# Prompt tiles 1 to 6 in pairs on one stream of weights, in a hybrid decoder step

## The chip, the core and the metric

The kernel runs on one core of a Trainium2 chip. The metric is the time of one execution in microseconds (us) on the device. The core has a matrix engine (TensorE, PE in the profile; PEld is its weight load), VectorE (DVE), ScalarE (ACT), GpSimd (POOL), SyncE (SP, which here only issues DMAs) and 16 DMA engines that all queues share.

## What is computed

One layer of a decoder for 1024 prompt rows and 8 sample rows, all in float32, model width 1024. For the prompt, cut to what matters (`expert_u` and `expert_v` are `peer_u` and `peer_v`, tables of 16384 rows of 1024):

```python
xn = rms_norm(hp, attn_norm_g)
q_lat, ckv, krope, rq, rk, rv, rg, ga, gb = split(xn @ w_in)
q = rms_norm(q_lat, q_norm_g) @ w_uq
o_lat = attention over all earlier rows (8 heads)
o_ret = retention, a state carried from chunk to chunk of 128 rows (4 heads)
o_a = (o_lat @ w_uv) @ w_oa
o_b = (silu(rg) * group_norm(o_ret)) @ w_ob
hp = hp + (sigmoid(ga) * o_a + sigmoid(gb) * o_b) @ w_out
# experts
q = rms_norm(hp, ffn_norm_g) @ w_q             # 8 heads x 2 x 128
s = q . sub_keys; top 16 of each half; top 16 of their sums   # 128 experts per row
act = gelu(expert_u[eid] . t)
hp = hp + sum over the 128 experts of (g * act) * expert_v[eid]
y = rms_norm(hp, final_norm_g)
```

The sample rows do the same against a paged cache of 4096 positions each and a stored retention state.

## The kernel before

**Tiles.** The prompt is 8 tiles of 128 rows, t = 0 to 7; T = 8 stands for the sample. Each engine's program is written out by hand in the same order and meets the others at semaphores (`Signal`, `Jobs`; a `Jobs` object also hands out PSUM banks in a fixed rotation, `may_fill`, `wait_filled`, `wait_drained`).

**The front of a tile** is a generator per engine (`pe_front`, `act_front`, `dve_front`, `sp_front`) of 64 stages: lat, uq, reto, squares, normed, keys, 8 heads with the halves of the rg and ob blocks among them, oa, gate, merge, out, x2, wq, pqT, top, top, then the next tile's xT and linA, end. linA (the first 2720 columns of `w_in`), uq, rg, ob, oa, gate, out and wq are products with weights that don't fit in SBUF. They are streamed: `loads` lists weight DMAs of two slices of 128 rows by at most 512 columns (0.52 MB), which `sp_blocks` issues on SP into four places (`WSLOTS`), and `pe_block` (L818) multiplies them. A pass over all weights is 43.8 MB: linA 11.1, uq 1.2, rg 4.2, ob 4.2, oa 2.1, gate 8.4, out 4.2, wq 8.4.

**Sharing.** For some blocks tile t multiplies the weights with the next tile's x as well (L827) and keeps the result in a place of the key and value arrays that is still free (`SHARED`, `homes`, `act_keep`): rg and gate for tile 2; linA, rg and half of gate for tile 4; linA for tile 6 and for the sample. Then these blocks aren't streamed for that tile. In all 339.6 MB of weights are streamed.

**The experts** of tile t run beside the front of tile t+1. `pool_gathers` (L723) gathers, with one indirect DMA each, 128 rows of 4 KB of `peer_u` and then of `peer_v` into a ring of nine rows' places (`RING`), the v row 20 steps (`LAG`) behind the u row of the same expert. VectorE multiplies a u row with `px` (the tile's normed x, copied by `dve_commit`) and sums (L2136). A v row is added with its coefficient either by VectorE into `xr` (L2162) or by TensorE, as two matmuls of a diagonal made by ACT (L2242) into PSUM (L1185). `on_pe` says which: 636 of 1024 v rows are on TensorE.

`beside` weaves the two: after each stage of the front every engine takes so many turns of its `experts` generator, a turn being two steps (two u rows and two v rows). For tiles 1 to 7 it is 64 turns in 64 stages, one each; the sample has 74 turns in 114 stages (`SAMPLE_SHARES`), of which 35 stand beside 65 stages of its paged attention.

**Search.** During wq, pqT, top, xT and linA VectorE finds the top 16 (`choose`, and the steps at L1665 to L1945) and writes `pe_id`, the list of the experts; the next gathers wait for it (`chosen`).

Of the kernel before, what the change touches and what calls it, by code (L numbers as in the profile page):

```python
# [19 lines left out]
ds = bass.ds  # L20
# [43 lines left out]
class Jobs:  # L64


    def __init__(self, filled, drained, order, banks, blocks, before=None):
        self.filled, self.drained, self.banks, self.before, self.blocks = filled, drained, banks, before, blocks
        self.at, self.fills, self.total, fills = {}, {}, 0, 0
        for t, name, n in order:  # L70
            for i in (range(n) if isinstance(n, int) else n):
                at = self.at.setdefault((t, name), {})
                at[len(at) if isinstance(n, int) else i] = self.total
                self.fills.setdefault((t, name), {})[len(at) - 1 if isinstance(n, int) else i] = fills
                self.total += 1
                fills += 0 if name in blocks else 1

    def bank(self, t, name, i=0):
        return self.banks[self.at[t, name][i] % len(self.banks)]

    def may_fill(self, pe, t, name, i=0):
        j = self.at[t, name][i]
        if self.before is not None and j < len(self.banks):
            pe.wait_ge(self.before.drained, self.before.total)
        if j >= len(self.banks):
            pe.wait_ge(self.drained, j + 1 - len(self.banks))
# [10 lines left out]
def program(nc, a, out, const):  # L97
# [41 lines left out]
    def first(n):  # L139
        return range(count[n])  # L140

    SHARED = {2: {"rg": first("rg"), "gate": first("gate")},
              4: {"linA": first("linA"), "rg": first("rg"), "gate": range(2)},
              6: {"linA": first("linA")},
              T: {"linA": first("linA")}}

    def shared(t, name, i):
        return i in SHARED.get(t, {}).get(name, ())

    def whole(t):  # L150
        return all(shared(t, name, i) for name in ("linA", "rg", "gate") for i in first(name))

    x_loaded = [t for t in range(T + 1) if not whole(t)]
    norm_order = []
    for t in range(T + 1):
        norm_order += [("next", t + 1)] if t > 0 and t not in SHARED and t + 1 in SHARED else []
        norm_order += [("own", t)] if t in x_loaded else []
    kept = {}
    for t in SHARED:
        for name in ("linA", "rg", "gate"):  # L160
            for i in SHARED[t].get(name, ()):
                kept[t, name, i] = len(kept)

    loads, load_at = [], {}
    order = [(0, "linA")]
    for t in range(T + 1):
        order += [(t, name) for name in ("uq", "rg", "ob", "oa", "gate", "out", "wq")]
        order += [(t + 1, "linA")] if t < T else []
    for t, part in order:
        for i, (name, w, c, wd) in enumerate(b for b in stream if b[0] == part):  # L170
            if shared(t, name, i):
                continue
# [10 lines left out]
    with ExitStack() as ctx:  # L183
# [29 lines left out]
        pages_reg = sb("pages_reg", NB * NPAGES, I32)  # L213
# [10 lines left out]
        def value_place(j):  # L224
            return value[:, j, :]

        homes = {2: {"linA": [key_place(3, 0), key_place(3, 1), key_place(4, 0), key_place(4, 1), value_place(4), value_place(3)],
                     "rg": [key_place(5, 0), key_place(5, 1)],
                     "gate": [key_place(6, 0), key_place(6, 1), key_place(7, 0), key_place(7, 1)]},
                 4: {"linA": [value_place(4), key_place(5, 0), key_place(5, 1), key_place(6, 0), key_place(6, 1), value_place(5)],  # L230
                     "rg": [key_place(7, 0), key_place(7, 1)],
                     "gate": [value_place(6), value_place(7)]},
                 6: {"linA": [key_place(6, 0), key_place(6, 1), key_place(7, 0), key_place(7, 1), value_place(6), value_place(7)]},
                 T: {"linA": [KV[96:96 + NB, D + i * BW:D + (i + 1) * BW] for i in range(NA)]}}
        next_x = {2: key_t[:, :, 2 * P:3 * P], 4: key_t[:, :, 4 * P:5 * P], 6: key_t[:, :, 5 * P:6 * P],
                  T: KV[96:96 + NB, 0:D].rearrange("p (k d) -> p k d", k=KC)}

# [6 lines left out]
        pe_id = [sb(f"pe_id{i}", P, U32) for i in range(2)]  # L244
        pg = [sb(f"pg{i}", P) for i in range(2)]
# [18 lines left out]
        t2, oret = wide[:, 0:D], wide[:, D:2 * D]  # L264
        qb = sb("qb", NH * HD)
# [9 lines left out]
        ssq = sb("ssq", 2 * PH)  # L275
        rstd_q = sb("rstd_q", 2 * PH)
        sv = sb("sv", 2 * PH * TOPK)
        si = sb("si", 2 * PH * TOPK, U32)
        sif = sb("sif", 2 * PH * TOPK)
        ts_ = sb("ts_", P)  # L280
        tp = sb("tp", P, U32)
        tq = sb("tq", P, U32)
        tf = sb("tf", P)
        i0, i1 = sb("i0", P), sb("i1", P)
        gs = sb("gs", 2 * PH)

# [34 lines left out]
        p_id = pe_id[T % 2][:, 0:PH]  # L321
# [19 lines left out]
        def prob_groups(t):  # L341
# [2054 lines left out]
```

## Time and profile before

| what | us |
|---|---|
| median of 3 runs | 4175.75 |
| runs, lowest to highest | 4164.13 to 4177.3 |
| span of the profiled execution | 4170.0 |

The profile is of one execution. Its page has the busy time of each engine, the DMA queues with their packets, and the costliest groups of instructions; the trace behind it can be asked for windows (busy time of each engine, the TensorE clock that was granted as a share of 2.4 GHz, the mean busy share of the DMA engines and the rate in GB/s), for one line of the code, and for instructions in order of time. One float32 matmul shows as two records. A busy share of the DMA engines of 1.00 or a little above means that they always have a packet under way.

### The profile page before, as it was taken

To read this page: it belongs to the slowest core of one execution; us is meant where nothing else is said; L and a number is where in the kernel's file an instruction comes from. 1 tells how busy PE (TensorE), PEld (TensorE's weight loads), DVE (VectorE), ACT (ScalarE), POOL (GpSimd) and SP (SyncE) were. 2 spreads that over 40 slices of the span, in tenths; PEclk is the share of its full clock that TensorE was granted. 3 is DMA by queue.
4 is the path that set the end of the run, shared out by engine and by line. 5 is a ranking of instruction groups with operands and counts; after the bars stand their busy time and mean duration, and the time that the engine had idled before them with its cause. 6 is when DMAs were issued, how large, how long until landed. Compare 5 with 4: busy or idle time off the path is not lost.

```text
span 4170.0 us, 39232 instructions
## 1 busy us (share of the span) xinstructions
PE 3270.2 (78%) x11253; PEld 1605.8 (39%) x11253; DVE 2704.6 (65%) x6214; ACT 739.7 (18%) x2273; POOL 2494.4 (60%) x2069
## 2 busy tenths in 40 slices
PE   7877877767888877867988777877898777799854
PEld 3334333332344332423444333433353323466532
DVE  2156568766876578766876577657875686655544
ACT  2112111220112111211121022202131120211111
POOL 0005766777666767776666667666667675544452
PEclk9998999988999999889989999999999997899976
DMA  5668999999999999999999999999999999999996
GB/s 184 219 225 301 402 391 400 353 403 381 398 372 376 403 395 343 365 402 402 384 369 398 402 371 364 382 402 398 390 389 398 397 349 346 327 320 323 327 387 232
DMA packets 580362, 1498.19 MB, mean 359 GB/s; under 512 B 90506, under 2 KB 147475, under 8 KB 580147
## 3 DMA queue, kind: packets, MB, share of 16 engines
q0 software_dynamic: 297216, 1082.26, 67.8%
q1 hardware_dynamic: 242850, 401.10, 26.7%
q10 hardware_dynamic: 40082, 12.32, 1.2%
q8 instruction: 92, 1.51, 0.1%
q14 instruction: 122, 1.00, 0.1%
HBM read 1485.33 MB, written 10.13 MB: 359 GB/s over the span
## 4 chain that ended last, share of the span: by engine, by line
PE 35%; DMA 24%; POOL 16%; issue 11%; DVE 10%; ACT 3%; another core or an unknown queue 1%; ACTq 0%; SPq 0%; DVEq 0%; POOLq 0%
POOL rows L723 15%; DMA rows<-in_peer_v_dram,pe_id 14%; PE PS L1185 12%; PE PS L818 11%; DMA rows<-in_peer_u_dram,pe_id 4%; PE PS L1102 3%; DVE rows L2136 3%; PE PS L827 2%; DMA wbuf<-in_w_in_dram 2%; DMA wbuf<-in_peer_w_q_dram 2%; DMA wbuf<-in_w_out_dram 2%; PE PS L783 1%; DVE xr L2162 1%; PE PS L963 1%
## 5 line engine op out<-in xcount | busy, mean ns | idle before, releaser
L723 POOL DMA_INDIRECT rows<-in_peer_u_dram,pe_id x1024 | 1241.3, 1212 | 919.7 <-PE PS L1185 308.9
L1185 PE MATMUL PS<-rows,diags 128*128 128x512 f32 x2544 | 1357.0, 666 | 457.4 <-DMA rows<-in_peer_v_dram,pe_id 394.8
L723 POOL DMA_INDIRECT rows<-in_peer_v_dram,pe_id x1024 | 1233.8, 1205 | 697.0 <-DVE dots L2136 379.1
L2136 DVE CUSTOM_DVE_ANT_0 rows<-rows,px 128x1024 f32<-128x1024 f32 x1024 | 1242.2, 1223 | 503.0 <-DMA rows<-in_peer_u_dram,pe_id 477.7
L1185 PEld LDWEIGHTS PS<-rows,diags 128*128 128x128 f32 x2544 | 490.8, 208 | 1105.4 <-issue 987.6
L818 PE MATMUL PS<-wbuf,xt 128*128 128x512 f32 (+1 forms) x1696 | 781.1, 597 | 81.4 <-DMA wbuf<-in_w_in_dram 38.3
L2162 DVE SCALAR_TENSOR_TENSOR xr<-rows,gcoef,xr 128x1024 f32<-128x1024 f32 x388 | 498.4, 1285 | 158.9 <-issue 146.5
L818 PEld LDWEIGHTS PS<-wbuf,xt 128*128 128x128 f32 x1696 | 322.1, 197 | 510.4 <-issue 364.2
L818 PE MATMUL PS<-wbuf,wide 128*128 128x512 f32 (+1 forms) x736 | 344.8, 610 | 37.4 <-ACT wide L1292 15.2
L2242 ACT ACTIVATE diags<-ident,gcoef 128x128 f32<-128x128 f32 x636 | 231.1, 399 | 203.7 <-PE PS L1185 81.7
L818 PEld LDWEIGHTS PS<-wbuf,wide 128*128 128x128 f32 x736 | 145.1, 202 | 221.8 <-issue 163.2
L783 PE MATMUL PS<-ident,WK 128*128 128x128 f32 x572 | 96.5, 313 | 93.4 <-DVE WK L1855 51.2
L827 PE MATMUL PS<-wbuf,KV 128*128 128x512 f32 (+1 forms) x352 | 156.0, 565 | 0.0
L783 PEld LDWEIGHTS PS<-ident,WK 128*128 128x128 f32 x572 | 79.0, 162 | 141.5 <-DVE WK L1855 58.8
L1281 ACT ACTIVATE z<-PS 128x512 f32<-128x512 f32 (+1 forms) x60 | 32.8, 567 | 474.5 <-PE PS L827 188.8
L963 PE MATMUL PS<-KV,WK 128*128 128x64 f32 x576 | 83.1, 293 | 30.0 <-ACT WK L1436 25.6
L1281 ACT ACTIVATE WK<-PS 128x512 f32<-128x512 f32 x42 | 25.1, 597 | 433.3 <-PE PS L818 328.3
L943 PE MATMUL PS<-KV,qt 96*128 96x512 f32 (+3 forms) x192 | 79.1, 522 | 26.6 <-DVE mx L1804 23.2
L827 PEld LDWEIGHTS PS<-wbuf,KV 128*128 128x128 f32 x352 | 65.7, 190 | 77.0 <-issue 77.0
L963 PEld LDWEIGHTS PS<-KV,WK 128*128 128x128 f32 x576 | 74.3, 203 | 45.9 <-ACT WK L1436 33.3
L1804 DVE CUSTOM_DVE_ANT_0 WK<-PS,WK 128x128 f32<-128x128 f32 (+7 forms) x64 | 48.2, 754 | 56.6 <-PE PS L943 53.6
L1431 ACT ACTIVATE WK<-WK,nmx 128x128 f32<-128x128 f32 (+7 forms) x64 | 49.5, 774 | 198.2 <-DVE nmx L1808 173.6
(374 smaller groups left out, 2665.6 us busy)
## 6 DMA issues: line engine op xcount, KB each, us to landing
wbuf<-in_w_in_dram SPq DMA_DIRECT2D x278, 512.0 KB
wbuf<-in_peer_w_q_dram SPq DMA_DIRECT2D x136, 512.0 KB
wbuf<-in_w_out_dram SPq DMA_DIRECT2D x68, 512.0 KB
wbuf<-in_w_ob_dram SPq DMA_DIRECT2D x66, 512.0 KB
wbuf<-in_w_oa_dram SPq DMA_DIRECT2D x36, 512.0 KB
rows<-in_peer_u_dram,pe_id POOLq DMA_INDIRECT x1028, 4.3
rows<-in_peer_v_dram,pe_id POOLq DMA_INDIRECT x1024
KV<-in_cache_ckv_dram SPq DMA_DIRECT2D x128, 128.0 KB
```

Of the source, the lines that this page charges most:

```text
L723: pool.indirect_dma_start(row_slot(kind, n), None, a["peer_u" if kind == "u" else "peer_v"][0], bass.IndirectOffsetOnAxis(ap=pe_id[t % 2][ ...
L783: last = nc.tensor.transpose(b[0:m, k * n:(k + 1) * n], src, ident[0:n, 0:n])
L818: last = nc.tensor.matmul(bnk, lhs[:, (k0 + j) * P:(k0 + j + 1) * P], block_w[:, j * wd:(j + 1) * wd], start=(k0 + j == 0), stop=(n == n0 ...
L827: last = nc.tensor.matmul(other, next_lhs(t, k0 + j), block_w[:, j * wd:(j + 1) * wd], start=(k0 + j == 0), stop=(n == n0 + slots - 1 and ...
L943: last = nc.tensor.matmul(DD.bank(tj, "score", h)[:, i:i + w], qt[0:HD, h * P:(h + 1) * P], key_t[0:HD, h, i:i + w], start=True, stop=True)
L963: last = nc.tensor.matmul(bank[6][:, h * VH:(h + 1) * VH], pt[:, k * P:(k + 1) * P], value[:, k, h * VH:(h + 1) * VH], start=(k == 0), sto ...
L1102: last = nc.tensor.matmul(PS[:, at_:at_ + P], qsc[b % 2][:, k * P:(k + 1) * P] if k < 8 else qsc_rope[b % 2], blocks_of[:, k] if k < 8 els ...
L1185: last = nc.tensor.matmul(bank[3 + 4 * c], diag(n), row_slot("v", n)[:, c * 512:(c + 1) * 512], start=start, stop=stop)
L1281: return nc.scalar.activation(dst[:, at_:at_ + wd], b[:, 0:wd], func, scale=scale)
L2136: V.tensor_tensor_reduce(out=row, in0=row, in1=px[:, :], scale=1.0, scalar=0.0, op0=ALU.mult, op1=ALU.add, accum_out=dots[:, at_:at_ + 1]) ...
L2162: V.scalar_tensor_tensor(out=y[:, :], in0=row_slot("v", n), scalar=gcoef[:, g % 2 * TOPK + k:g % 2 * TOPK + k + 1], in1=y[:, :], op0=ALU.m ...
L2242: nc.scalar.activation(diag(n), ident[:, :], ACT.Copy, scale=gcoef[:, g % 2 * TOPK + k:g % 2 * TOPK + k + 1]).then_inc(diag_ready.sem, 1)
```

## The change

**Units.** `UNITS = [(0,), (1, 2), (3, 4), (5, 6), (7,)]`. The front of a unit of two runs the tiles' own stages one after the other (lat to heads and ov, 26 stages each, uq streamed for each), and then rg, oa, gate 0 and 1, ob, gate 2 and 3, out, wq and the next unit's linA once for both: `pe_block` multiplies each load with both tiles' x in turn. linA of a unit's first tile is still multiplied with the following tile's x and kept (`homes`), so tile 2, 4, 6 and the sample have theirs that way; tiles 1, 3, 5, 7 and 0 stream it. In all 255.0 MB of weights are streamed: nine uq, five linA, six of all else. A block stage is now one load, not two.

**What has to wait in DRAM.** SBUF doesn't hold both tiles' results. The first tile's retention output goes to `late_o` and comes back to z (`z_in`), the second tile's turned x goes to `late_xt` and comes back as well; for tiles 2, 4, 6 and 7 the residual sum and the normed x go to `late_x` and `late_px` and come back when their experts begin (`late_x_in`, `px_in`), sent by ACT. ACT also stores y, which SP did. Gates are drained in halves and used in halves (`gate_used`), the search works on two lists of 512, `sv`, `si` and `ssq` are there twice, `pe_id` and `pg` three times, PSUM bank 6 joins the rotation in the block stages, and the page ring of the sample has 15 places, not 16.

**Turns.** The turns of a unit are dealt by weights of its stages (`BESIDE`): 0, 64, 128, 128 and 72 turns for the five units, 130 for the sample. `on_pe` goes by the stage's name: all v rows on TensorE (`ALL_ON_PE`), two of three (`MOST_ON_PE`: heads and pages), or every second (`HALF_ON_PE`: the stages that stream weights). That gives 725 v rows on TensorE.

The diff, cut:

```diff
+    UNITS = [(0,), (1, 2), (3, 4), (5, 6), (7,)]
...
+    order = [(0, "linA", range(NA))]
+    for u, tiles in enumerate(UNITS):
+        order += [(t, "uq", range(NU)) for t in tiles]
+        order += [(tiles[0], name, part) for name, part in (("rg", range(2)), ("oa", range(2)), ("gate", range(2)), ("ob", range(2)),
+                                                            ("gate", range(2, 4)), ("out", range(2)), ("wq", range(4)))]
+        order += [(LEADS[u + 1], "linA", range(NA))] if LEADS[u + 1] < T else []
...
+        deals = [dealt(names, UNIT_TURNS[u], lambda i, n: BESIDE[n]) for u, names in enumerate(unit_names)]
+        STEPS = T * NPAIR + LAG
+        deals.append(dealt(sample_names, STEPS // 2 - sum(UNIT_TURNS), sample_weight))
...
+            stage = turn_stage[min((n + LAG) // 2, len(turn_stage) - 1)]
+            on_pe.append(stage in ALL_ON_PE or (stage in MOST_ON_PE and n % 3 > 0) or (stage in HALF_ON_PE and n % 2 == 1))
...
+        def pe_block(pe, tiles, name, i, lhs, banks=None):
+
+            n0, slots = load_at[tiles[0], name, i]
+            for n in range(n0, n0 + slots):
+                _, _, _, k0, kn, _, wd = loads[n]
+                block_w = w_place(n)
+                pe.wait_ge(*w_arrived(n))
+                for j in range(kn):
+                    for x, t in enumerate(tiles):
+                        if banks is None and k0 + j == 0:
+                            A.may_fill(pe, t, name, i)
+                        b = A.bank(t, name, i) if banks is None else banks[x]
+                        last = nc.tensor.matmul(b[:, 0:wd], lhs[x][:, (k0 + j) * P:(k0 + j + 1) * P], block_w[:, j * wd:(j + 1) * wd],
+                                                start=(k0 + j == 0), stop=(n == n0 + slots - 1 and j == kn - 1))
+                last.then_inc(w_used, 1)
+                yield name
...
+                    if step % NPAIR == 0 and step // NPAIR in LATE:
+                        px_in.wait(dve, LATE.index(step // NPAIR))
...
+                if n >= 0 and n % NPAIR == 0 and n // NPAIR in LATE:
+                    late_x_in.wait(dve, LATE.index(n // NPAIR))
...
+                t, after = divmod(step, NPAIR)
+                if after == 0 and t in LATE:
+                    k = LATE.index(t)
+                    u_used.wait(act, t - 1)
+                    late_out.wait(act, k)
+                    act.dma_start(px[:, :], late_px[k]).then_inc(px_in.sem, 16)
+                if after == LAG + 3 and 0 < t < T:
+                    y_ready.wait(act, t - 1)
+                    act.dma_start(out["y_p"][0][ds((t - 1) * P, P), :], xr[(t - 1) % 2][:, :]).then_inc(y_stored, 16)
+                if after == LAG + 19 and 0 < t and t + 1 in LATE:
+                    k = LATE.index(t + 1)
+                    act.wait_ge(y_stored, 16 * t)
+                    late_out.wait(act, k)
+                    act.dma_start(xr[(t + 1) % 2][:, :], late_x[k]).then_inc(late_x_in.sem, 16)
...
-FRONT_YIELDS = 64
-SAMPLE_YIELDS = 114
-SAMPLE_SHARES = ((14, 17), (65, 35), (32, 22))
-LAST_ON_DVE, LAST_ON_PE = (74, 74), (17, 52)
-PAGE_SLOTS = 16
+SAMPLE_SHARES = ((14, 22), (65, 66), (32, 42))
+PAGE_SLOTS = 15
...
-VECTOR_TURNS = ((0, 7), (47, 51), (63, 64))
-ALONE_TURNS = {3: ((51, 63),), 5: ((51, 63),), 7: ((51, 63),)}
-TWICE_TURNS = {1: ((25, 33),), 2: ((51, 63),), 3: ((25, 29),), 4: ((51, 63),)}
+UNIT_TURNS = (0, 64, 128, 128, 72)
+BESIDE = {"lat": 1.5, "uq": 1.0, "reto": 1.5, "squares": 1.5, "normed": 1.5, "keys": 1.5, "head": 2.0, "ov": 1.5, "rg": 0.25, "oa": 0.25,
+          "gate": 0.25, "ob": 0.25, "merge": 2.0, "out": 0.25, "x2": 2.0, "wq": 0.3, "pqT": 1.0, "top": 1.0, "xT": 1.0, "linA": 0.4,
+          "end": 0.0}
+ALL_ON_PE = ("lat", "uq", "reto", "squares", "normed", "keys", "ov", "merge", "x2", "pqT", "top", "xT")
+MOST_ON_PE = ("head", "page")
+HALF_ON_PE = ("ret", "rg", "oa", "gate", "ob", "out", "wq", "linA")
```

## Rows read from the trace of the kernel before

**Rows 1.** The page's head: span, then busy time of each engine.
```profile
span 4170.0 us, 39232 instructions
...
PE 3270.2 (78%) x11253; PEld 1605.8 (39%) x11253; DVE 2704.6 (65%) x6214; ACT 739.7 (18%) x2273; POOL 2494.4 (60%) x2069
```
**Rows 2.** The page's DMA queues: packets, MB, share of 16 engines.
```profile
q0 software_dynamic: 297216, 1082.26, 67.8%
q1 hardware_dynamic: 242850, 401.10, 26.7%
```
**Rows 3.** Windows by phase: stretch, length, engines' busy us, granted clock, DMA share, GB/s.
```profile
0.00:322.00 322.00, 245.20 (x669) 121.72 (x669) 97.06 (x405) 56.94 (x170) 9.80 (x14) 0.90 0.64 210
322.00:3453.00 3131.00, 2490.54 (x6943) 1153.40 (x6943) 2206.64 (x5013) 565.71 (x1679) 2151.44 (x1771) 0.93 1.00 383
3453.00:3600.00 147.00, 95.95 (x316) 46.57 (x317) 95.22 (x203) 24.11 (x86) 79.96 (x67) 0.74 0.95 337
3600.00:3935.00 335.00, 309.50 (x2049) 218.15 (x2051) 197.56 (x364) 51.05 (x170) 157.08 (x140) 0.97 0.97 328
3935.00:4105.00 170.00, 104.15 (x1036) 55.83 (x1027) 73.86 (x110) 30.75 (x115) 78.04 (x63) 0.75 0.97 369
4105.00:4170.00 65.00, 24.90 (x249) 10.14 (x247) 34.24 (x123) 11.08 (x55) 18.10 (x16) 0.63 0.39 139
```
**Rows 4.** The line that ends a tile's latents: count, duration, first and last start.
```profile
L1713 DVE SCALAR_TENSOR_TENSOR z<-z,nr,kv_gain x9: 477/513/526, 66.5 to 3453.0; 128x256 f32<-128x256 f32 x9
```
**Rows 5.** VectorE in order of time: start, length, line, operation, tiles.
```profile
298.22 0.92 DVE L2227 COPY px<-WK 128x1024 f32<-128x1024 f32 x1
...
321.58 0.48 DVE L1713 SCALAR_TENSOR_TENSOR z<-z,nr,kv_gain 128x256 f32<-128x256 f32 x1
```
**Rows 6.** Windows: five with gathers alone, two with weights beside, one shared linA.
```profile
780.00:835.00 55.00, 43.59 (x133) 22.81 (x131) 37.41 (x90) 15.60 (x47) 39.60 (x36) 0.88 0.93 332
940.00:980.00 40.00, 25.15 (x39) 8.81 (x38) 33.28 (x57) 2.64 (x8) 30.65 (x26) 0.62 0.97 361
...
1670.00:1720.00 50.00, 41.63 (x146) 23.88 (x146) 35.33 (x85) 16.29 (x48) 37.81 (x35) 0.92 0.95 345
...
2445.00:2540.00 95.00, 62.99 (x134) 22.47 (x133) 75.96 (x228) 17.29 (x50) 74.59 (x61) 0.98 0.93 334
2580.00:2600.00 20.00, 18.36 (x75) 10.86 (x74) 15.55 (x40) 7.80 (x19) 13.31 (x13) 1.00 1.01 398
...
2260.00:2440.00 180.00, 139.45 (x330) 58.66 (x331) 107.98 (x223) 24.22 (x83) 115.28 (x97) 0.94 1.03 402
2700.00:2860.00 160.00, 120.81 (x274) 50.95 (x273) 96.00 (x177) 17.88 (x56) 112.47 (x85) 0.94 1.03 400
2000.00:2080.00 80.00, 77.80 (x186) 34.44 (x185) 68.26 (x179) 8.60 (x23) 49.23 (x43) 1.00 1.02 390
```
**Rows 7.** TensorE in order of time: shared linA of tile 3, then transposes of tile 6.
```profile
1113.32 1.88 PE L1185 MATMUL PS<-rows,diags 128*128 128x512 f32 x4
1115.04 1.88 PE L818 MATMUL PS<-wbuf,xt 128*128 128x512 f32 x4
1116.75 1.88 PE L827 MATMUL PS<-wbuf,KV 128*128 128x512 f32 x4
...
1184.90 0.71 PE L818 MATMUL PS<-wbuf,xt 128*128 128x160 f32 x4
...
2559.81 1.04 PE L783 MATMUL PS<-ident,WK 128*128 128x128 f32 x8
```
**Rows 8.** GpSimd in order of time: two gathers back to back.
```profile
2494.20 0.94 POOL L723 DMA_INDIRECT rows<-in_peer_u_dram,pe_id  x1 [0.30 <-issue]
2495.44 0.93 POOL L723 DMA_INDIRECT rows<-in_peer_v_dram,pe_id x1 [0.31 <-issue]
```
**Rows 9.** The page's group of v rows on TensorE.
```profile
L1185 PE MATMUL PS<-rows,diags 128*128 128x512 f32 x2544 | 1357.0, 666 | 457.4 <-DMA rows<-in_peer_v_dram,pe_id 394.8
```
**Rows 10.** DMA issues: tiles, queue, count, KB, us to landing.
```profile
final_gain<-in_final_norm_g_dram ACTq DMA_DIRECT2D x1, 512.0 KB, 7.5
```

More of the change, by code:

```diff
@@ L136, in program @@
     KPS = 2
[L139 to L157, printed above, removed]
+    assert T == 8
+    UNITS = [(0,), (1, 2), (3, 4), (5, 6), (7,)]
+    PAIRS = [u for u, tiles in enumerate(UNITS) if len(tiles) == 2]
+    unit_of = {t: u for u, tiles in enumerate(UNITS) for t in tiles}
+    LEADS = [tiles[0] for tiles in UNITS] + [T]
+    SHARED = [t for t in range(T) if t not in LEADS] + [T]
@@ L158, in program, with pair_of @@
+    LATE = [2, 4, 6, 7]
+    def pair_of(t):
+        return PAIRS.index(unit_of[t])
+    norm_order = [("own", 0)]
+    for u in range(len(UNITS)):
+        nxt = LEADS[u + 1]
+        norm_order += [("own", nxt)] + ([("next", nxt + 1)] if nxt + 1 in SHARED else [])
+    x_loaded = [t for kind, t in norm_order if kind == "own"]
     kept = {}
     for t in SHARED:
-        for name in ("linA", "rg", "gate"):
-            for i in SHARED[t].get(name, ()):
-                kept[t, name, i] = len(kept)
+        for i in range(NA):
+            kept[t, i] = len(kept)
@@ L173, in program @@
+    order += [(T, name, range(count[name])) for name in ("uq", "rg", "ob", "oa", "gate", "out", "wq")]
+    for t, part, which in order:
+        chosen_blocks = [b for b in stream if b[0] == part]
+        for i in which:
+            name, w, c, wd = chosen_blocks[i]
             k = w.shape[0] // P
@@ new lines, in program @@
+        tile_names = ["lat"] + ["uq"] * 4 + ["reto", "squares", "normed", "keys"] + ["head"] * (2 * NH) + ["ov"]
+        unit_names = []
+        for tiles in UNITS:
+            unit_names.append(tile_names * len(tiles) + ["rg"] * 8 + ["oa"] * 4 + ["gate"] * 8 + ["ob"] * 8 + ["gate"] * 8 + ["merge"]
+                              + ["out"] * 8 + ["x2"] * len(tiles) + ["wq"] * 16 + ["pqT"] * 2 + ["top"] * 4 + ["xT"]
+                              + ["linA"] * (4 * NA) + ["end"])
+        sample_names = (["lat"] + ["uq"] * 2 + ["ret"] * 8 + ["reto", "squares", "normed"] + ["page"] * (NB * NPAGES // 4) + ["keys"]
+                        + ["rg"] * 4 + ["ob"] * 4 + ["oa"] * 2 + ["gate"] * 8 + ["merge"] + ["out"] * 4 + ["x2"] + ["wq"] * 8
+                        + ["pqT", "top", "end"])
@@ L598, in sp_front @@
                              knat[:, NOPE:HD]).then_inc(ckv_stored, 16)
[L599 to L610 removed]
+                if t != last:
+                    sp_rope(sp, t + 1)
@@ new lines, in sp_unit @@
+            if len(tiles) == 2:
+                k = PAIRS.index(u)
+                DJ.wait_drained(sp, last, "stateU")
+                sp.wait_ge(ckv_stored, 32 * (last + 1))
+                late_o_out.wait(sp, k)
+                sp.dma_start(z0, late_o[k]).then_inc(z_in.sem, 16)
+                late_xt_out.wait(sp, k)
+                sp.dma_start(z1, late_xt[k]).then_inc(z_in.sem, 16)
+            for name, which in (("rg", range(2)), ("oa", range(2)), ("gate", range(2)), ("ob", range(2)), ("gate", range(2, 4))):
+                sp_blocks(sp, lead, name, which)
```

1857 lines of the change are left out of this document (1082 added, 775 removed).

## The prediction

> **Words used here.** A turn is one pass of `experts`: two u gathers and two v gathers of 128 rows of 4 KB, 2.10 MB, and two v rows to be summed. A load is one weight DMA, 0.52 MB (a few are narrower). A block stage is a stage that streams weights.
>
> **What bounds the kernel now.** First the page's head [rows 1]: no compute engine is busy over 78% of the span. Then the DMA queues [rows 2]: the gathers' queue fills 67.8% and the queue of the plain loads 26.7% of 16 engines, 94.5% together. Then the windows by phase [rows 3]: from 322 to 3453 us the DMA share is 1.00 at 383 GB/s. Ahead of it (tile 0, no gathers) it is 0.64, and only the last 65 us fall off. So time should follow bytes, and the diff removes bytes. But the reader should cut the middle phase finer, because 383 is a mean of two speeds [rows 6]. Where weights run beside gathers, two stretches show 400 and 402 GB/s at share 1.03. Where gathers run alone, the rows show 332, 361, 345, 334 and once, for 20 us, 398. The 334 lies beside the search for the top 16, where VectorE has the most other work; the other four, weighted by their lengths, give 351, and I take 350. GpSimd issues a gather each 1.24 us at best [rows 8], so 423 GB/s is its ceiling; in the lone stretches it gets to one in 1.5 to 1.6 us (61 in 95 us) [rows 6].
>
> Prices: a turn alone costs 2.10/350 = 6.0 us; a turn beside weights (2.10 MB + the weights' MB)/400, thus 5.24 us for the turn itself.
>
> I try them on the kernel before. From tile 1's latents (321.6 us) to the sample's (3453.0), both starts of the same line [rows 4, 5], there are 7 x 64 = 448 turns, one per stage. 20 stages of each tile stream nothing, and 56 more stages are shared ones that find their result kept: 196 turns alone, 252 beside 252.4 MB of weights. 196 x 6.0 + (252 x 2.10 + 252.4)/400 = 1174 + 1952 = 3126 us; the trace has 3131. I keep both prices.
>
> **What TensorE costs.** In linA of tile 3, shared with tile 4, TensorE runs without a gap: four records (two matmuls of 512 columns) start 1.72 us apart, so 0.86 us each, and a v row is also 1.72 [rows 7]. A load used by two tiles is 4 matmuls: 3.44 us. The last linA block (160 columns) is about 0.55 us for two. Four transposes take about 0.9 us [rows 7]. In the window 2000 to 2080, shared linA as well, TensorE is busy 77.8 of 80 us [rows 6]: where two tiles share a load, it is the bound already, even at one turn per 2 loads.
>
> **The change, part by part.**
>
> Weights. Before 339.6 MB are streamed: nine passes of 43.8 MB less what is shared. After: nine uq (10.6), five linA (55.7), six of the rest (188.7): 255.0. Removed: 84.6 MB. Added: late_o, late_xt (three each), late_x, late_px (four each), written and read: 28 x 0.52 = 14.7 MB. Net -70 MB.
>
> Where the turns go. BESIDE and UNIT_TURNS decide it; by the formula in `dealt` the units get 0, 64, 128, 128, 72 turns and the sample 130 (before: 74). Within a unit of 128: 90 in the two tiles' own stages (8 of them beside uq), 25 in the block stages, 13 in merge, x2, pqT, top, xT. So 95 turns run alone, 8 beside uq, and only 25 beside 84 loads. For 64 turns it is 47, 4 and 13; for tile 7's unit 55 (its linA stages stream nothing), 4 and 13.
>
> Start. Tile 0's rg and ob leave the gaps among its heads (32 matmuls, 27 us), and linA of tile 1 now carries tile 2 (40 x 0.86 + 8 x 0.27 = 37 us). Bounds 0 (all beside the loads, DMA share 0.64 there [rows 3]) and 64; I take 45: tile 1's latents at 367.
>
> Unit (1, 2): 47 x 6.0 = 282; uq (4 x 2.10 + 2.4)/400 = 27. Block stages: 240 matmuls of rg, oa, gate, ob, out, wq: 206 us; linA for two tiles 80 x 0.86 + 16 x 0.27 = 73; transposes and key scores there about 20; 13 v rows on TensorE 22: 321 us. DMA would need (13 x 2.10 + 42.6)/400 = 175. TensorE decides, and its granted clock was 0.94 to 1.00 in busy stretches [rows 6]: 321/0.97 = 331. Sum 640, ends at 1007.
>
> Units (3, 4) and (5, 6): 95 x 6.0 = 570; 48; block stages 206 + 73 + 20 + 25 x 1.72 = 342, /0.97 = 353 (DMA: 238, so it idles a third of that time, and a ring of nine rows can't work ahead). Sum 971 each, where before two tiles took 2 x 447. Ends: 1978, 2949.
>
> Unit (7): 55 x 6.0 = 330; 24; (13 x 2.10 + 31.5)/400 = 147; TensorE needs 103 for one tile's weights and is covered. 501, ends at 3450.
>
> Sample. Before it took 717 us with 74 turns, at DMA share 0.95 to 0.97 in its three phases [rows 3]. 56 more turns, beside pages and weights: 56 x 5.24 = 293. The page phase stays with DMA: 66 turns want 264 gathers, 264 x 1.24 = 327 us of issue, under its time. 1010 us, ends at 4460.
>
> New waits. For tiles 2, 4, 6, 7 VectorE stands at `px_in` until ACT has sent u_used -> late_px -> px; queued behind it are the next dots and, through the ring, the gathers. A 512 KB load landed 7.5 us after its issue at the quiet start [rows 10], against 0.92 us for the old copy [rows 5]. The ring covers about half: 4 x 3.5, 15 us (bounds 0 and 60, under DMA load). The stores of y and the reloads of x move from SP to ACT, where `y_ready` and `late_out` are waited for ahead of the next diags and drains; xr is double buffered and ACT is busy 18% [rows 1]: I take 0, bounds 0 and 20. SP gains the two z loads, each behind `late_o_out` and `late_xt_out` and ahead of the rg loads: both are long done when the second tile reaches its heads, where no weights are wanted: 0. The 14.7 MB fall mostly in block stages with idle DMA: 0, bounds 0 and 42.
>
> The even split. v rows on TensorE rise from 636 (2544 records [rows 9], four to a row) to 725. In block stages half a row per gather pair stays on TensorE, the bound there: 25 rows, 43 us in each large unit, is in the sum. All on VectorE would give that back; all on TensorE would cost 43 more.
>
> Sum: 4460 + 15 = 4475 of span; the median of the runs is 5.75 above the profiled span of 4170.0: 4481.
>
> **A rule that speaks otherwise.** The trace shows 400 to 402 GB/s over stretches of 160 and 180 us [rows 6]. The Trainium skill, DMA: Bandwidth & Descriptors, Where 436 GB/s comes from, says that transfers between HBM and SBUF are bound by HBM at about 358 GB/s for a core. By that rule nothing is gained by mixing, and only bytes count: 1498 - 70 = 1428 MB by 358 is about 3990 us, as an estimate from that page. The rows over 358 speak against it.
>
> **Rivals.**
> 1. Bytes decide: the DMA queues stay full, also in the block stages. -70 MB at 383 GB/s [rows 3] is -182 us, +60 for start and px: 4054 (3994 to 4140). For it: share 1.00 over 3131 us. Against: four matmuls per load is arithmetic, and the ring holds 4.7 MB at most. It decides if a large unit takes under 890 us. Chance 0.21.
> 2. Gathers alone reach 398, as in 2580 to 2600: 292 turns x 0.73 = -213: 4268 (4190 to 4380). Chance 0.16.
> 3. Worse: chains of merge, x2 and the drains of two tiles leave TensorE idle in the block stages, or the granted clock falls to the 0.74 and 0.75 of two phases of the sample [rows 3]: each of the three block parts then costs some 90 us more, over 4590. Chance 0.04.
> 4. Gains and losses cancel, 4163 to 4188: 0.04.
> Forecast, 4380 to 4590: 0.55.
>
> **Numbers.** A measurement of this kernel can tell about 0.3% from no change. Faster 0.21, same 0.04, slower 0.16 + 0.55 + 0.04 = 0.75. Range 4060 to 4590: it leaves out about half of rival 1 and all of rival 3, 0.15 in all. The mechanism that would overturn the sign is rival 1.
>
> **What the profile after should show.** HBM read down by about 78 MB and written up by about 7; DMA share near 0.7 in the block stages of units (1, 2), (3, 4), (5, 6), with TensorE over 95% busy; 340 to 360 GB/s in the heads; latents of tile 3 near 1007, of tile 5 near 1978, of tile 7 near 2949, of the sample near 3450; the sample about 1010 us. I am wrong if the heads run at 400, if the block stages take under 300 us, or if the large units take under 900.

## The result and the profile after

The changed kernel takes 4475.45 us (median of 4 runs, 4468.95 to 4510.15) against 4169.94 us of the kernel before in the same session: a ratio of 1.0755, 95% interval 1.071 to 1.08. It is slower, by 305 us of median. The profiled execution's span is 4467.5 us, 2 us under its own run's time.

The head of the page after, its DMA queues and the share of each engine in the chain that ended last; beside them the px wait from the table of waits, and the v rows' group, to be held against [rows 1, 2 and 9]:

```profile
span 4467.5 us, 39744 instructions
...
PE 3488.3 (78%) x11585; PEld 1691.4 (38%) x11585; DVE 2577.5 (58%) x6119; ACT 762.7 (17%) x2334; POOL 2365.0 (53%) x2069
...
q0 software_dynamic: 297216, 1082.26, 65.4%
q1 hardware_dynamic: 197666, 314.45, 20.6%
...
HBM read 1404.99 MB, written 17.47 MB: 318 GB/s over the span
...
PE 35%; POOL 18%; issue 16%; DVE 13%; DMA 12%; another core or an unknown queue 3%; ACT 2%; ACTq 0%; DVEq 0%; POOLq 0%; SPq 0%
...
L1351 PE MATMUL PS<-rows,diags 128*128 128x512 f32 x2900 | 1604.2, 690 | 598.1 <-DMA rows<-in_peer_v_dram,pe_id 512.3
```
```profile
DVE rows L2507 <- DMA px<-late_px: 19.8, 3, 7.4
```

The plain loads fell from 401.10 to 314.45 MB, the gathers are what they were, and yet the two queues fill 86.0% of the span where they filled 94.5%. The page's total is 1425 MB where it was 1498. 73 MB less and 305 us more: bytes don't set the time. The loss is idle DMA. Windows of the kernel after, with the columns of [rows 3], cut at the latents (L1954), at the end of the heads and at the first MAX8: unit (1, 2) in two rows, unit (3, 4) in three, then unit (7) in two, its last 52 us again, and the sample:

```profile
339.00:588.00 249.00, 181.53 (x519) 92.88 (x520) 171.23 (x367) 61.62 (x181) 176.95 (x153) 0.85 0.93 338
588.00:978.00 390.00, 356.02 (x940) 168.68 (x939) 194.61 (x666) 63.23 (x196) 98.45 (x84) 0.96 0.69 232
978.00:1502.00 524.00, 378.72 (x963) 175.36 (x964) 327.65 (x631) 94.77 (x276) 385.45 (x347) 0.88 0.97 362
1502.00:1772.00 270.00, 251.26 (x623) 113.96 (x622) 91.35 (x162) 39.66 (x119) 103.33 (x89) 0.96 0.83 290
1772.00:1957.00 185.00, 157.84 (x439) 74.82 (x437) 168.32 (x611) 32.77 (x108) 91.23 (x76) 0.97 0.84 294
...
2934.00:3162.00 228.00, 179.45 (x534) 88.42 (x534) 146.20 (x275) 49.49 (x129) 165.35 (x147) 0.89 0.95 353
3162.00:3477.00 315.00, 225.71 (x517) 93.83 (x516) 178.37 (x471) 44.96 (x135) 169.23 (x142) 0.89 0.93 343
3477.00:4467.00 990.00, 681.38 (x3869) 381.47 (x3869) 611.78 (x1133) 137.22 (x486) 582.32 (x507) 0.84 0.96 353
```
```profile
3425.00:3477.00 52.00, 21.51 (x25) 6.35 (x24) 48.95 (x130) 2.55 (x7) 35.57 (x28) 0.57 0.83 290
```

What to see, in unit (3, 4). First 524 us of the tiles' own stages at 362 GB/s, TensorE busy 72% and VectorE 63%, GpSimd issuing 347 gathers. Then 270 us in which TensorE is busy 93% and the rate is 290 GB/s. Then 185 us, from the first step of the search for the top 16 to the next latents, in which the busiest engine is not TensorE (85%) but VectorE (91%). Unit (5, 6) looks the same (977 us). The kernel before ran at share 1.00 throughout this phase [rows 3].

### The profile page after: what moved, and what is told of

It is laid out like the page before. It is cut to its first block, busy times and chain, and to the rows that moved or that the text cites. A ratio compares the mean times of both kernels' runs of the same rounds, so it can differ in the third digit from the quotient of the medians.

```text
span 4467.5 us, 39744 instructions
## 1 busy us (share of the span) xinstructions
PE 3488.3 (78%) x11585; PEld 1691.4 (38%) x11585; DVE 2577.5 (58%) x6119; ACT 762.7 (17%) x2334; POOL 2365.0 (53%) x2069
## 3 DMA queue, kind: packets, MB, share of 16 engines
q1 hardware_dynamic: 197666, 314.45, 20.6%
## 4 chain that ended last, share of the span: by engine, by line
PE 35%; POOL 18%; issue 16%; DVE 13%; DMA 12%; another core or an unknown queue 3%; ACT 2%; ACTq 0%; DVEq 0%; POOLq 0%; SPq 0%
PE PS L884 18%; POOL rows L820 18%; DMA rows<-in_peer_v_dram,pe_id 8%; PE PS L1351 8%; DVE rows L2507 3%; PE PS L941 2%; PE PS L949 2%; DMA rows<-in_peer_u_dram,pe_id 1%; PE PS L864 1%; DVE xr L2535 1%; DMA wbuf<-in_w_in_dram 1%; PE PS L1268 1%; PE PS L1302 1%; PE PS L969 1%
## 5 line engine op out<-in xcount | busy, mean ns | idle before, releaser
L1351 PE MATMUL PS<-rows,diags 128*128 128x512 f32 x2900 | 1604.2, 690 | 598.1 <-DMA rows<-in_peer_v_dram,pe_id 512.3
L820 POOL DMA_INDIRECT rows<-in_peer_u_dram,pe_id x1024 | 1150.0, 1123 | 1125.6 <-PE PS L1351 488.0
L1351 PEld LDWEIGHTS PS<-rows,diags 128*128 128x128 f32 x2900 | 583.9, 216 | 1384.0 <-issue 1298.7
L2535 DVE SCALAR_TENSOR_TENSOR xr<-rows,gcoef,xr 128x1024 f32<-128x1024 f32 x299 | 383.9, 1284 | 78.7 <-issue 50.8
L884 PE MATMUL PS<-wbuf,xt 128*128 128x512 f32 x800 | 397.1, 604 | 20.0 <-DMA wbuf<-in_w_in_dram 9.5
L884 PE MATMUL PS<-wbuf,z 128*128 128x512 f32 x752 | 384.4, 596 | 0.9 <-DMA wbuf<-in_w_oa_dram 0.7
L941 PE MATMUL PS<-wbuf,xt 128*128 128x512 f32 (+1 forms) x480 | 225.0, 566 | 15.7 <-ACT xt L1451 6.9
L884 PEld LDWEIGHTS PS<-wbuf,xt 128*128 128x128 f32 x800 | 150.0, 193 | 203.5 <-issue 171.1
L884 PE MATMUL PS<-wbuf,wide 128*128 128x512 f32 (+1 forms) x416 | 195.9, 580 | 25.4 <-ACT z L1451 9.5
L884 PEld LDWEIGHTS PS<-wbuf,z 128*128 128x128 f32 x752 | 143.5, 191 | 183.3 <-issue 177.4
L941 PEld LDWEIGHTS PS<-wbuf,xt 128*128 128x128 f32 x480 | 88.2, 195 | 113.6 <-issue 89.0
```

The source lines that it names most:

```text
L820: pool.indirect_dma_start(row_slot(kind, n), None, a["peer_u" if kind == "u" else "peer_v"][0], bass.IndirectOffsetOnAxis(ap=pe_id[t % 3][ ...
L884: last = nc.tensor.matmul(b[:, 0:wd], lhs[x][:, (k0 + j) * P:(k0 + j + 1) * P], block_w[:, j * wd:(j + 1) * wd], start=(k0 + j == 0), stop ...
L941: last = nc.tensor.matmul(A.bank(t, "linA", i)[:, 0:wd], xt[:, (k0 + j) * P:(k0 + j + 1) * P], block_w[:, j * wd:(j + 1) * wd], start=(fir ...
L1351: last = nc.tensor.matmul(bank[3 + 4 * c], diag(n), row_slot("v", n)[:, c * 512:(c + 1) * 512], start=start, stop=stop)
L2535: V.scalar_tensor_tensor(out=y[:, :], in0=row_slot("v", n), scalar=gcoef[:, g % 2 * TOPK + k:g % 2 * TOPK + k + 1], in1=y[:, :], op0=ALU.m ...
```

## The experiments

Every ratio below is to the kernel before in the same session, so kernels of two sessions are compared by their ratios; 0.01 is 42 us. A unit's time is split into "heads", its latents to the last head, and "blocks", from there to the next latents (in the kernel after 245 + 394, 523 + 455, 524 + 453 and 228 + 315 us for units (1, 2), (3, 4), (5, 6) and (7)).

**The deal of the turns (e1).** Nothing but weights in the list of shares: 67 of a large unit's 128 turns come beside the block stages, not 25.

```diff
-BESIDE = {"lat": 1.5, "uq": 1.0, "reto": 1.5, "squares": 1.5, "normed": 1.5, "keys": 1.5, "head": 2.0, "ov": 1.5, "rg": 0.25, "oa": 0.25,
-          "gate": 0.25, "ob": 0.25, "merge": 2.0, "out": 0.25, "x2": 2.0, "wq": 0.3, "pqT": 1.0, "top": 1.0, "xT": 1.0, "linA": 0.4,
+BESIDE = {"lat": 1.0, "uq": 0.6, "reto": 1.0, "squares": 1.0, "normed": 1.0, "keys": 1.0, "head": 0.9, "ov": 1.0, "rg": 0.75, "oa": 0.75,
+          "gate": 0.75, "ob": 0.75, "merge": 1.0, "out": 0.75, "x2": 1.0, "wq": 0.75, "pqT": 1.0, "top": 1.0, "xT": 1.0, "linA": 0.7,
```


> The changed kernel with its turns dealt otherwise inside each unit, nothing else: by the new weights 34, 67, 67 and 48 turns stand in the stages that stream weights (before the edit 13, 25, 25 and 21), and 25, 50, 50 and 18 in the tiles' own stages (45, 90, 90, 40). My theory (in the block stages TensorE is the bound and DMA idles, in the tiles' stages gathers run alone at 6.0 us a turn): unit (1, 2) falls to 299/0.97 + 34 x 1.72/0.97 + 28 x 6.0 + 16 = 552 us, the large units to (67 x 2.10 + 42.6)/400 + 55 x 6.0 + 38 = 827, unit (7) by 18: 4475 - 394 = 4081 us, under the kernel before at 4170. Rival 'waits': the block stages are long because the drains, gates and sums of two tiles follow one another; then more turns there lengthen them, and the time stays within 60 us of 4475. Rival 'pace': a gather takes 1.5 us of GpSimd wherever it stands; then 2048 of them give the same total and the gain is under 100 us.

Measured: 4158.91 us, ratio 0.9939 (0.992 to 0.9958), the one kernel here that beats the kernel before, by 0.6%. The large units take 865 and 866 us, heads 299 and 302, blocks 565 and 564. Its windows for unit (3, 4), heads, blocks up to the first MAX8, and from there:

```profile
915.00:1215.00 300.00, 238.72 (x734) 123.70 (x734) 196.33 (x413) 75.81 (x214) 217.92 (x190) 0.91 0.96 355
...
1215.00:1547.00 332.00, 297.83 (x705) 131.04 (x706) 202.63 (x332) 47.05 (x144) 233.38 (x195) 0.96 1.02 396
...
1547.00:1780.00 233.00, 188.12 (x500) 86.26 (x498) 214.43 (x682) 37.48 (x125) 150.49 (x128) 0.95 0.97 360
```

40 turns out of the heads give back 224 us, 5.6 each; 42 more beside the block stages (and two fewer in merge to xT) cost 110, 2.6 each: by the prices their transfers are 220 us of DMA, and half of that falls into time in which DMA was idle. So the deal is the loss, some 340 us by the two ratios (312 by the two profiled spans), and all else of the change, with this deal, is a small gain, 25 us by the ratio. What pairs, split and the way through DRAM each give to it was not taken apart. The sum had promised 4081, 78 us less. 332 us do run at 396 GB/s as priced; the last 233 run at 360 with VectorE busy 92%.

**v rows of the block stages on VectorE alone (e2)** (units only; the sample keeps its split):

```diff
             stage = turn_stage[min((n + LAG) // 2, len(turn_stage) - 1)]
+            if stage in HALF_ON_PE and (n + LAG) // 2 < sum(UNIT_TURNS):
+                on_pe.append(False)
+                continue
             on_pe.append(
```


> The changed kernel with the even split undone in the units' block stages: all v rows there go to VectorE, none to TensorE (the sample keeps its split). My theory: in the three units of two tiles TensorE is the bound there and loses 13, 25 and 25 rows of 1.72 us, at a granted clock of 0.97: 4475 - 112 = 4363 us. Rival 'waits' (VectorE and ACT chains bound the block stages): VectorE gets 84 more rows of 1.28 us in the way of its gates and searches: 4475 to 4560. Rival 'bytes' (DMA bound everywhere): no change.

Measured: 4493.25 us, ratio 1.0745 (1.0717 to 1.0774): no gain, a plain miss, and within the rival's 4475 to 4560. In unit (3, 4) the blocks take 256 us up to the first MAX8 (14 less) and 191 behind it (6 more). In all the blocks of the three pairs are 9, 8 and 4 us shorter and those of unit (7), which the edit reaches too, 11 us longer. The window of those 191 us, TensorE's longest wait there, and the same end of the unit in order of time:

```profile
1751.00:1942.00 191.00, 138.84 (x390) 65.15 (x388) 182.26 (x622) 29.47 (x97) 91.44 (x76) 0.89 0.81 287
```
```profile
PE PS L867 <- DVE z L1957: 34.3, 1, 34.3
```
```profile
1908.24 0.43 PE L952 MATMUL PS<-wbuf,KV 128*128 128x160 f32 x2
1943.00 1.33 PE L867 MATMUL PS<-ident,z 128*128 128x128 f32 x5 [34.32 <-DVE z L1957]
```

TensorE ends linA at 1908.7 and stands 34 us until VectorE, busy 182 of 191 us, has chosen the experts of two tiles one after the other and comes to the latents.

**The second tile's products cut (e3).** In all block stages but linA the second tile is multiplied with the first 128 rows of each block's weights alone, 104 matmuls of a pair left out, so the second tile's results are not the reference's; all else stays (the cut diff only moves its `stop` flag besides).

```diff
                     for x, t in enumerate(tiles):
+                        if x == 1 and k0 + j > 0:
+                            continue
...
```


> Measures the matmul count by itself. In rg, oa, gate, ob, out and wq of the three pairs the second tile is multiplied with the first 128 rows of each weight block only; 104 matmuls per pair are left out, so the second tile's results are not the reference's. All loads, drains, waits and turns stay. My theory: 104 x 0.86/0.97 = 92 us off each pair's block stages, until DMA becomes their bound in the large units (238 us): 4475 - 276 = 4199 us. Rival 'waits': the chains remain, under 100 us in all. Rival 'bytes': no change.

Measured: 4317.95 us, ratio 1.032 (1.0285 to 1.0355). The blocks of the pairs take 329, 388 and 389 us, 64 to 67 less, not 92. TensorE does carry the block stages, but ahead of the first MAX8 not alone: 90 of the 104 matmuls stood there (180 records fewer on tile wbuf), 77 us at 0.86 each, and 59 us went, for there the DMA queues are full now. Behind it stood only 14, 12 us, and 9 us went, although VectorE is busy 167.50 of 176 us. The first row is the heads, then the blocks in two:

```profile
918.00:1456.00 538.00, 388.00 (x965) 180.20 (x966) 327.03 (x630) 94.53 (x276) 398.11 (x347) 0.86 0.96 352
1456.00:1667.00 211.00, 176.34 (x444) 77.89 (x443) 91.83 (x165) 40.09 (x120) 104.82 (x89) 0.97 0.99 371
1667.00:1843.00 176.00, 147.96 (x408) 69.80 (x406) 167.50 (x610) 32.05 (x108) 91.97 (x76) 0.94 0.88 310
```

The total gives less than the 196 us of the blocks: 146 by the spans, 181 by the ratios. The heads of the large units, which the edit does not touch, take 538 and 535 us, 15 and 11 more. Their 347 gathers hold GpSimd 398 us where they held it 385; e7 below comes back to that.

**The even deal with VectorE's v rows (e4)** (the edits of the first two together):

> Both edits together: the turns dealt more to the block stages, and all v rows there on VectorE. My theory: against the first of them alone unit (1, 2) loses another 34 x 1.72/0.97 = 60 us (TensorE's bound there falls to 308 us, DMA wants 285), the large units nothing, for their blocks are bound by DMA already (459 us): 4081 - 60 = 4021 us. VectorE then has 2 x 1.22 + 2 x 1.28 = 5.0 us a turn in a stage of 6.8 us a turn, besides its search: if that is too much, the time is above that of the first edit alone.

Measured: 4218.41 us, ratio 1.0081 (1.0052 to 1.0109), 59 us behind the even deal alone. VectorE is busy 243 of the 254 us behind the first MAX8. In the last 64 us of the unit:

```profile
1724.00:1788.00 64.00, 0.49 (x4) 0.24 (x2) 62.69 (x146) 1.56 (x6) 38.18 (x32) 0.53 0.77 259
```

That pointed at VectorE as the place where e2's gain went, and the next test put a price on it.

**The search's first steps twice (e6).**

```diff
-                steps = ("max", "index") if part == 0 else ("replace", "second", "second index")
+                steps = ("max", "index", "max", "index") if part == 0 else ("replace", "second", "second index")
...
             for step in ("max", "index", "replace", "second", "second index"):
+                if step in ("max", "index"):
+                    top_step(link, step, cand, NCAND, ts_, tp, range(PH))
+                    link.join(dve)
                 top_step(link, step, cand, NCAND, ts_, tp, range(PH))
```


> The two first steps of each top 16 search of a tile (MAX8 and FIND_INDEX8, over the lists and over the candidates) are done twice with the same result, 12.3 us more on VectorE for a tile and nothing on another engine. Theory: from the first MAX8 to the next latents a unit of two tiles is set by VectorE's search, so each of the three large units grows by about 25 us, the single ones by 0 to 12: 4475 + 74 = 4550, up to 4575. Rival: TensorE sets this stretch as it sets the rest of the block stages: under 4500.

Measured: 4559.52 us, ratio 1.0923 (1.0884 to 1.0963), about 70 us over the change by the ratios and inside the theory's 4550 to 4575. Work that only VectorE has shows in the time. The added steps are 11.0 us of VectorE for a tile, not 12.3 (its busy time of the whole run is 2665.4 us, 87.9 more, over eight tiles), so 22 for a large unit, and the blocks of the large units grew by 17 and 19 us. With e3, where 9 of 12 us taken from TensorE in the same stretch came out as well, that suggests that the two engines hold this stretch by turns: time put on VectorE shows, and time taken from TensorE shows too.

**Rows to TensorE instead (e9, e10)**, in two steps. First all v rows of the block stages (the lines of e2 with `True`):

> The other side of e2_blocks_dve: in the block stages of the units (rg to linA) every v row is summed on TensorE, so up to the first MAX8 a large unit has some 13 rows more there, and 12 more from there to the next latents. If TensorE sets the block stages throughout, as the prediction has it, each row costs 1.72 us: +43 us for a large unit, +22 for unit (1, 2): 4585. Theory since e2 and e6: the first part grows by 22 us and the second, where VectorE is the later engine and is relieved of 12 x 1.28 us, by nothing or less: 4475 + 2.5 x (7 to 22) = 4490 to 4530.

Measured: 4572.23 us, ratio 1.0962 (1.0939 to 1.0985). The blocks grew by 20, 37 and 24 us in the three pairs. For the total the prediction's view (4585) came closer than my new theory (4490 to 4530), for the large units' blocks (43 more) the truth lies between the two. Up to the first MAX8 they grew by 22 and 21 us, as the new theory had it; behind it, where nothing should have been lost, by 15 and 3, to 200 and 188 us. Then the rows by load, VectorE up to out, TensorE in wq and linA:

```diff
+                on_pe.append(stage in ("wq", "linA"))
```


> The v rows of the block stages go where e2 and e6 say that there is room: in rg, oa, gate, ob and out all to VectorE, in wq and linA, beside the search, all to TensorE. Theory: 14 us less ahead of the first MAX8 of a large unit (what e2 saved there), 0 to 7 less behind it, half of that in unit (1, 2): 4475 - 35 to - 52 = 4423 to 4440. Rival (who sums a row does not matter, e2 saved nothing for another reason): 4475, within 15 us.

Measured: 4499.45 us, ratio 1.0787 (1.0766 to 1.0807), no gain again, where 4423 to 4440 was expected. Its windows for unit (3, 4), before and behind the first MAX8:

```profile
1513.00:1775.00 262.00, 234.55 (x589) 106.19 (x588) 103.14 (x173) 37.40 (x112) 102.31 (x90) 0.97 0.85 301
1775.00:1975.00 200.00, 178.34 (x484) 83.67 (x483) 154.41 (x600) 35.76 (x118) 88.44 (x76) 0.97 0.79 274
```

With the rows there on TensorE it is TensorE that is busy 89% behind the first MAX8, with all on VectorE it is VectorE with 95%, and both take longer (200 and 188 us in the two large units, 191 and 193) than half and half (185 in both). Ahead of the first MAX8 the rows on VectorE saved 8 and 6 us here, not 14. Together the four placements say that the last part of a unit has two bounds that lie side by side, and that the split of the change stands near the best point between them: no placement of rows made the kernel faster.

**The same split with the even deal (e11).** The edits of e1 and e10:

> e1_even_deal with the v rows split as in e10. Ahead of the search the DMA queues are full there (share 1.02), so nothing is to be had from the rows; behind the first MAX8 VectorE is busy 214 of 233 us and sums 24 rows: moving them to TensorE (188 of 233 us) relieves it by 31 us and loads TensorE by 41. Theory: TensorE and VectorE only change places, 4140 to 4175. Rival, VectorE alone held that stretch: 10 to 20 us less for a large unit, 4110 to 4135.

Measured: 4183.66 us, ratio 1.0021 (1.0005 to 1.0036), 34 us behind the even deal by the ratios. "Only change places" (4140 to 4175) was close, 9 us short; the rival, VectorE alone (4110 to 4135), is out. Most of the loss lies where nothing was expected from the rows: up to the first MAX8 the large units take 343 and 341 us, 11 more each, behind it 246 and 236, 13 and 2 more. Why the first part grew stays open.

**Who empties the rows in the heads (e5).**

```diff
+            if stage == "head":
+                on_pe.append(True)
+                continue
```


> Every v row that falls in the stage `head` is summed on TensorE (the changed kernel leaves a third of them to VectorE). What paces the gathers in the heads, 1.49 us each? Theory: the gathers' own queue does; who empties a row does not matter: 4475, within 15 us. Rival: the rows come free late because VectorE has its dots and softmax there; then the heads, 1300 us in all, go some 2 to 4% faster: 4420 to 4450.

Measured: 4505.65 us, ratio 1.0796 (1.0757 to 1.0835), whose interval meets that of the change; by the medians it is 15 us above the theory's band, and it is not faster, as the rival wanted. Unit (3, 4)'s heads take 525 us with 347 gathers, as before the edit, though 121 rows of the whole kernel moved from VectorE to TensorE. Those of unit (5, 6) take 529 (524 before the edit). So VectorE's release of rows does not pace the lone gathers.

**A ring of eight (e7).**

```diff
-    RING = 9
+    RING = 8
```


> The ring of gathered rows has eight slots and not nine, nothing else changes. Theory A: the gathers in the lone stretches are paced by the DMA queues themselves (share 0.97), which eight rows in flight fill as well: 4475 to 4520. Theory B: the ring paces them, nine slots for one round of issue, landing and use; then a turn alone takes 6.0 x 9/8 = 6.75 us, 292 of them +219 us, and the sample, whose pages fill in only partly, 0 to 100 more: 4690 to 4790.

Measured: 4555.74 us, ratio 1.0909 (1.0871 to 1.0946), some 64 us over the change: neither theory. The heads of the large units grow by 17 and 20 us (539 us at 351 GB/s for 987 to 1526), a ring that alone paced them would have added 60; the sample grows by 25. GpSimd in order of time in a head of the kernel after shows what else does:

```profile
1400.17 1.15 POOL L820 DMA_INDIRECT rows<-in_peer_v_dram,pe_id  x1 [0.30 <-issue]
1401.62 1.54 POOL L820 DMA_INDIRECT rows<-in_peer_u_dram,pe_id  x1 [0.30 <-issue]
1403.47 1.22 POOL L820 DMA_INDIRECT rows<-in_peer_v_dram,pe_id  x1 [0.30 <-issue]
1404.99 0.94 POOL L820 DMA_INDIRECT rows<-in_peer_u_dram,pe_id  x1 [0.30 <-issue]
1406.23 1.02 POOL L820 DMA_INDIRECT rows<-in_peer_v_dram,pe_id  x1 [0.30 <-issue]
```

In these 6 us it waits for no row; gathers stand back to back and take 0.94 to 1.54 us each. In 978 to 1502 us the 347 of them are busy 385.45 us, with 0.30 us between them 490 of 524; in 27 cases GpSimd waits for a signal of another engine, 46 us in all. With eight places these waits are not longer (33 cases, 44 us), but the gathers are: 399.68 us for 348. So the lone gathers are paced mostly by GpSimd's own instructions, and these are longer than the 0.94 of [rows 8]. The heads of e3 say the same, 13 us more of gathers and 15 us more of time.

What draws them out no run has tested, but the trace of the kernel after narrows it. A full DMA queue is not needed: up to the first MAX8 of unit (3, 4), at share 0.83, the mean is 1.16 us (103.33 by 89), in the heads at 0.97 it is 1.11. What VectorE does beside them matters. Of all gathers of the run, 339 have no VectorE instruction in their first 0.93 us: 0.94 us on average, 1.08 at most. 105 have only VectorE instructions with one input there (the search, transposes, reductions, steps with a scalar): 0.94, 0.95 at most. 1353 have a dot of `rows` and `px` there: 1.21 on average, over 1.1 for 38% of them, up to 4.41. The other 267 lie between, near 1.12 and 1.24. The traces of the kernel before and of e1 show the same groups (0.94, 0.94 and 1.29; 0.94, 0.94 and 1.24). Why the eighth place or e3's edit changes the mean stays open.

**Two more deals (e8, e12).** One step further, 73 turns beside the blocks of a large unit (heads 0.7, the other stages of a tile 0.8):

> The even deal of e1_even_deal taken one step further: 73 of a large unit's 128 turns beside its block stages (67 in e1), 43 in the two tiles' own stages (50), 37 of 64 in unit (1, 2). By the prices 6.0 and 5.24 us some 20 turns gain 0.76 us each, 15 us: 4145. If in the block stages the DMA queues have already filled up and VectorE's search is late next, the gain is gone or turned: 4155 to 4190.

Measured: 4216.06 us, ratio 1.0098 (1.0064 to 1.0132). And fewer turns beside the search (linA 0.4, wq 0.6):

> e1_even_deal with 11 turns and not 18 beside linA of a large unit, the seven others put four into the tiles' own stages and three into the rest of the block stages. Theory: behind the first MAX8 a turn costs VectorE two dots and a v row, 3.9 us, and TensorE one v row, 1.7 us; taken out there it gives at most 7 x 3.9 = 27 us, and put in elsewhere it costs 4 x 6.0 + 3 x 5.24 = 40 us: 4159 + 3 x (0 to 13) = 4160 to 4195. Rival: the stretch costs more than its turns because its two engines wait for each other (DMA share 0.97 at 360 GB/s there), and giving it air pays: 4120 to 4150.

Measured: 4213.25 us, ratio 1.0112 (1.0091 to 1.0134). Both miss on the slow side. In the first the heads of unit (3, 4) lose 37 us and its blocks gain 50, 35 of them up to the first MAX8 (367 us at DMA share 0.99) and 15 behind it, so 7 more turns taken out of the heads no longer pay. In the second the stretch behind the first MAX8 lost 22 us of 233, near the 27 expected; the heads gained 26; and 21 came in the stretch between, with ten more gathers in it. VectorE's wait for px, in the totals of the table of waits of the even deal, of the first and of the second of these:

```profile
DVE rows L2507 <- DMA px<-late_px: 18.7, 3, 6.7
```
```profile
DVE rows L2507 <- DMA px<-late_px: 38.3, 3, 17.5
```
```profile
DVE rows L2507 <- DMA px<-late_px: 32.4, 3, 13.4
```

The change of tile has moved to a place where px comes late: VectorE waits 20 and 14 us more than in the even deal. By the ratios they lose 66 and 72 us to it, so px can be a fifth to a third of that at most; the rest stays open.

## Why the prediction was right, and where its terms were off

It said 4481 us, slower; 4475.45 was measured. By its own steps, in us of the profiled execution (the measured units hold their waits for px):

| step | predicted | measured |
|---|---|---|
| tile 1's latents | 367 | 339 |
| unit (1, 2) | 640 | 639 |
| unit (3, 4) | 971 | 979 |
| unit (5, 6) | 971 | 977 |
| unit (7) | 501 | 543 |
| sample | 1010 | 990 |
| px, all tiles | 15 | 19.8 |
| HBM read, written | -78, +7 MB | -80, +7 MB |
| v rows on TensorE | 725 | 725 |

Five of the six stretches miss by 28, 8, 6, 42 and 20 us, with both signs. That the forecast span, 4475 with px, is off by only 8 is luck. The mechanism is shown by the windows and by e1, e3 and e9; the closeness of the total is not.

- **The start.** The term of 45 us measured 17: most of tile 0's added matmuls found room beside its loads, nearer to the bound 0 than to 64.
- **Turns alone, 6.0 us.** It holds. The tiles' own stages of a large unit hold 82 turns alone and 8 beside uq by the sum, 540 us. The cut at the last head leaves the last two of them behind it (176 of 180 dots, 347 of 360 gathers lie in the 523 us). Up to the first matmul of a block stage, in the row below these points, unit (3, 4) takes 536 us. The rate is 362 GB/s, where 340 to 360 was forecast.
- **Block stages, TensorE.** The mechanism is shown by e3 and e9, the size is not right. From there on the sum gave a large unit 353 + 13 x 6.0 = 431 us; it takes 442. TensorE is busy 90% of the 455 us behind the last head and the DMA share is 0.83, where over 95% and near 0.7 were forecast; 0.7 fits unit (1, 2) alone (0.69). The failed part is the sentence that TensorE decides all of it. It decides the first 270 us; behind the first MAX8 VectorE's search for two tiles does as well. "All on VectorE would give that back", 43 us, failed for this reason: e2's blocks gave back 8 and 4 us in the large units and the kernel nothing. "All on TensorE would cost 43 more" was 24 to 37.
- **Unit (7), 42 us short.** The term 147 us for its loads took TensorE as covered and did not ask VectorE. The window of its last 52 us shows VectorE busy 49 and TensorE 21.5 at a granted clock of 0.57: the search again, here for one tile. e6, with 11.0 us more of it on VectorE, lengthened this part by 5 us only, and e2, with the rows on VectorE too, by 11, so the search is some of the cause; no run took this unit apart, and the rest is open.
- **The sample.** 56 turns more cost 990 - 717 = 273 us, 4.9 each, where 5.24 was taken.
- **The waits.** px is 7.4 us at most and 19.8 in three places, within its bounds and near the 15; in the chain that ended last it stands four times, 7.30, 6.79, 3.91 and 6.74 us. The stores of y, the reloads of x and of z show nowhere in that chain.
- **Rival 1, bytes decide**, needed a large unit under 890 us; it took 979. The even deal's large units (865) meet that condition, though its time is 4159 and not 4054: 40 turns in another place decide the sign. **Rival 2**, lone gathers at 398 GB/s, is out with 338 to 363 in the heads. **Rival 3**, idle TensorE in the block stages at a low clock, is out with shares of 88 to 91% at 0.95 to 0.97.
- **The rule weighed.** 396 GB/s over 332 us of the even deal speaks against about 358 GB/s from HBM for a core (the Trainium skill, DMA: Bandwidth & Descriptors, Where 436 GB/s comes from), as the rows of before did. The time was nowhere near the 3990 us that this bound gave.

The first matmul of the block stages of unit (3, 4), whose latents end at 978:

```profile
1514.70 1.02 PE L884 MATMUL PS<-wbuf,xt 128*128 128x512 f32 x2
```

## What to carry to other kernels

Sharing one stream of weights between two tiles doubles the matmuls per byte. Here it turned stages that were bound by transfers into stages bound by TensorE, and the idle DMA there is only worth something if other transfers are dealt into it: count for each stage both the bytes and the matmuls, and lay the gathers where the bytes are few. When work is moved off the engine that bounds a stage, look in that same stretch at the next engine's busy share first; at 91% beside 85% there was nothing to be had in either direction.

## What the runs showed of the hardware

- TensorE left idle showed a low granted clock: 0.53 in the window of e4 above (busy 0.5 of 64 us), so near the lower of its two levels (1.2 GHz), and 0.57 at the end of unit (7). It was still low when the work came back: in e4 0.79 over the next 12 us (1788 to 1800, TensorE busy 11.4), and 1.00 over the 20 us after that.
- One core moved 396 GB/s over 332 us when loads and gathers were mixed, and 338 to 363 in the heads, where gathers run almost alone; with the rows of the heads emptied by TensorE it was 361.
- A gather of 128 rows of 4 KB holds GpSimd for 0.93 to 0.94 us at best and 1.11 on average in the heads (385.45 us by 347). With 0.30 us between two, issue at that mean allows one in 1.41 us; one in 1.51 was measured.
- Gathers that start while VectorE runs nothing, or only instructions with one input, took 0.94 us on average; those that start beside a VectorE dot over two tiles in SBUF took 1.21 (the counts stand with e7). This is read from where they lie in the trace; no run changed it alone.
- One round of MAX8 and FIND_INDEX8 over a tile's 16 lists and 8 rows of candidates holds VectorE for 11.0 us, in instructions of 0.2 to 0.3 us. Of the 22 us that e6 added so to a large unit 17 to 19 came out in the time of its blocks.
